# Prologue of a hybrid decoder layer: another loading order, eight early projection groups, later norms of the memory and sample rows

### Which function is being tuned?

```
h = _rmsnorm(x, g_mix)
proj = h @ w_in
q, k, v, g, glu_in, q_xa, gate_logits = jnp.split(proj, SPLITS, axis=-1)
...
a, gt = jnp.split(glu_in, 2, axis=-1)            # ga and gg, 1024 channels each
u = a * jax.nn.sigmoid(gt)
ext = jnp.concatenate([conv_buf.astype(u.dtype), u], axis=1)
y = lax.conv_general_dilated(ext, conv_w[:, None, :], (1,), 'VALID', ...) + conv_b
...
kv = (_rmsnorm(mem, g_mem) @ w_mem_kv)           # 256 memory rows
```

### Which lines change?

In tile 0, rows 0 to 3 are loaded first, then the block `ga0` in two halves (asked for after the root of row 1), then rows 4 to 7 once the first half has landed; the taps are asked for after the root of row 3, `gg0` after that of row 5, and `ga1` and `gg1` after that of row 7. The memory rows and the constants behind them wait until `gg0` has landed. TensorE forms the `ga` groups of the channel steps 0 to 3 ahead of `glu(0)`: three with the first 512 tokens once rows 0 to 3 are turned, the fourth after row 4 is turned, four with the other 512 tokens after row 7. VectorE copies all eight to SBUF (`gab`) between its scalings. The norms and turns of the memory and sample rows move from ahead of `conv(0)` to behind `conv(1)`, their roots on GpSimd to behind the tap matrices of step 2, and the sample's GLU rows from steps 1 and 3 to steps 2 and 3.

```diff
@@ TensorE, glu
                     for name, free in (("ga", d_out), ("gg", a_out)):
+                        if u == 0 and cc < 4 and name == "ga":
+                            continue
                         blk = P + (name, j)
@@ TensorE, ahead of glu(0)
             if u == 0:
-                for c in range(NC):
+                def ga_kept(m, hf):
...
+                    pe.wait_ge(whalf.s, whalf.at(blk))
+                    if m == 0:
+                        pe.wait_ge(a_norm.s, a_norm.at(P + ("h", 4 * hf + 3), "T"))
...
+                    group8(PS[b], lambda kc: w[:, kc, C(m)], lambda kc: actT[:, kc, H(hf)]).then_inc(mm.s, mm.hit(*key))
...
+                for c in range(4):
                     norm_T(P + ("h", c))
+                for m in range(3):
+                    ga_kept(m, 0)
+                norm_T(P + ("h", 4))
+                ga_kept(3, 0)
+                for c in range(5, NC):
+                    norm_T(P + ("h", c))
+                for m in range(4):
+                    ga_kept(m, 1)
@@ TensorE, steps
-                if u == 0 and cc == 0:
+                if u == 0 and cc in (2, 3):
+                    s_glu(cc - 2)
+                if u and cc == 0:
+                    s_conv_turn()
+                conv(cc)
+                if u == 0 and cc == 1:
                     for c in range(2):
                         norm_T(("mem", c))
                     s_turn(("s", "h"), hs0)
-                if u == 0 and cc in (1, 3):
-                    s_glu(cc // 2)
-                if u and cc == 0:
-                    s_conv_turn()
-                conv(cc)
@@ VectorE
+        def kept(m, hf):
+            key = ("p", 0, "ga", m, hf)
+            dve.wait_ge(mm.s, mm.at(*key))
+            dve.tensor_copy(gab[2 * m + hf], PS[BANK[key]]).then_inc(d_out.s, d_out.hit("p", 0, "ga kept", m, hf))
+
         for c in range(NC):
             scaled(("p", 0, "h", c), merged[:, c, :], rowg)
+            if 3 <= c < 7:
+                kept(c - 3, 0)
+        for m in range(4):
+            kept(m, 1)
@@ GpSimd, ahead of the steps
-        loads(1)
-        pool.dma_start(out=wtab, in_=taps).then_inc(tapld.s, tapld.hit("all"))
         pool.wait_ge(const.s, const.at("all"))
         for c in range(NC):
             root(("p", 0, "h", c), 0, NI["p", 0, "h", c])
+            if c == 1:
+                for half in range(2):
...
+                    pool.dma_start(out=wbuf[0][:, k, :], in_=wsrc(WB[0])[:, k, :], max_dma_last_dim=2048).then_inc(
...
             if c == 3:
-                loads(3)
+                pool.dma_start(out=wtab, in_=taps).then_inc(tapld.s, tapld.hit("all"))
+            if c == 5:
+                loads(1)
+        loads(3)
         pool.wait_ge(tapld.s, tapld.at("all"))
         pool.wait_ge(const2.s, const2.at("all"))
         tap_matrices(0, 0)
         tap_matrices(0, 1)
-        for c in range(2):
-            root(("mem", c), 0, NI["mem", c])
-        s_root(("s", "h"), 32)
@@ GpSimd, steps
                 if cc + 2 < 8:
                     tap_matrices(u, cc + 2)
+                if u == 0 and cc == 0:
+                    for c in range(2):
+                        root(("mem", c), 0, NI["mem", c])
+                    s_root(("s", "h"), 32)
@@ SyncE, loads
-        for c in range(1, NC):
+        for c in range(1, 4):
+            first_rows(c)
+        sp.wait_ge(whalf.s, whalf.at(WB[0]))
+        for c in range(4, NC):
             first_rows(c)
         for dst, src in ((flat(cvp), cvph), (chant, chan)):
             sp.dma_start(out=dst, in_=src).then_inc(const2.s, const2.hit("all"))
+        sp.wait_ge(wcast[1].s, wcast[1].at(WB[1]))
         for c in range(2):
             load_x(("mem", c))
```

More of the change, by code:

```diff
@@ L305, in program @@
     pT_s = [tile("pT_s%d" % i, [2, 128], BF16, at=at + 5632) for i, at in enumerate((r_at + 16384, td_at))]
+    kTm_at = place[0]
     kTm = tile("kTm", [8, NMEM], BF16)
     vaug = tile("vaug", [2, NH, HD + 1], BF16)
+    gab = [tile("gab%d" % i, [512], at=r_at + 28864 + 2048 * i) for i in range(4)]
+    gab += [tile("gab%d" % (4 + i), [512], at=kTm_at + 2048 * i) for i in range(4)]
     PS = [es.enter_context(nc.psum_tensor("ps%d" % i, [128, 512], F32)).ap() for i in range(8)]
@@ L329, in program @@
     wcast = [counter("wblock_cast%d" % i, 16) for i in range(NW)]
+    whalf = counter("first_block_half_cast", 16)
     xld = [counter("x_loaded%d" % i, 16) for i in range(2)]
@@ L748, in glu @@
                     for name, free in (("ga", d_out), ("gg", a_out)):
+                        if u == 0 and cc < 4 and name == "ga":
+                            continue
                         blk = P + (name, j)
                         w = wblock(blk)
-                        if cc == 0 and name == "ga":
+                        if u and cc == 0 and name == "ga":
                             pe.wait_ge(a_norm.s, a_norm.at(P + ("h", 4 * hf + 3), "T"))
@@ L805, in tensor_program @@
             if u == 0:
-                for c in range(NC):
-                    norm_T(P + ("h", c))
+                def ga_kept(m, hf):
+                    blk = P + ("ga", 0)
+                    w = wblock(blk)
+                    pe.wait_ge(whalf.s, whalf.at(blk))
+                    if m == 0:
+                        pe.wait_ge(a_norm.s, a_norm.at(P + ("h", 4 * hf + 3), "T"))
+                    key = P + ("ga", m, hf)
+                    b, s, v = bank(key, d_out, *P, "ga kept", m, hf)
+                    if v:
+                        pe.wait_ge(s, v)
+                    group8(PS[b], lambda kc: w[:, kc, C(m)], lambda kc: actT[:, kc, H(hf)]).then_inc(mm.s, mm.hit(*key))
+                    last_of[blk] = key
+                ring["ids"] = ALL
+                for c in range(4):
+                    norm_T(P + ("h", c))
+                for m in range(3):
[6 more added lines that the diff above has]
+                    ga_kept(m, 1)
             def s_glu(j):
@@ L1292, in scalar_program @@
                     gate(cc + 2)
-                if u == 0 and cc == 0:
-                    for c in range(2):
-                        turned(("mem", c), memT)
-                    s_turned(("s", "h"))
                 if u and cc == 0:
@@ L1305, in scalar_program @@
                     act.activation(flat(extn), PSB[BANK[key]][:, 0:512], AF.Copy).then_inc(a_out.s, a_out.hit(*key))
-                if u == 0 and cc in (1, 3):
-                    s_gate_row(("s", "gg", cc // 2), AF.Sigmoid, d_out, "s", "ga", cc // 2, rows=NS)
+                if u == 0 and cc in (2, 3):
+                    s_gate_row(("s", "gg", cc - 2), AF.Sigmoid, d_out, "s", "ga", cc - 2, rows=NS)
                 if u and cc == 0:
@@ L1321, in scalar_program @@
                         a_state.s, a_state.hit(*P, "halo kept", cc))
+                if u == 0 and cc == 1:
+                    for c in range(2):
+                        turned(("mem", c), memT)
+                    s_turned(("s", "h"))
                 if u == 0 and cc == 5:
@@ L1699, in vector_program @@
         ins.then_inc(d_state.s, d_state.hit("halo"))
-        dve.memset(vaug[:, :, :, HD:HD + 1], 1.0)
         dve.wait_ge(const.s, const.at("all"))
         dve.wait_ge(rowld.s, rowld.at(0))
+        def kept(m, hf):
+            key = ("p", 0, "ga", m, hf)
+            dve.wait_ge(mm.s, mm.at(*key))
+            dve.tensor_copy(gab[2 * m + hf], PS[BANK[key]]).then_inc(d_out.s, d_out.hit("p", 0, "ga kept", m, hf))
         for c in range(NC):
             scaled(("p", 0, "h", c), merged[:, c, :], rowg)
+            if 3 <= c < 7:
+                kept(c - 3, 0)
+        for m in range(4):
+            kept(m, 1)
         for u in range(NTILES):
@@ L1713, in gated @@
                     key = P + ("ga", cc, hf)
-                    dve.wait_ge(mm.s, mm.at(*key))
+                    if u or cc >= 4:
+                        ga = PS[BANK[key]]
+                        dve.wait_ge(mm.s, mm.at(*key))
+                    else:
+                        ga = gab[2 * cc + hf]
+                        dve.wait_ge(d_out.s, d_out.at(*P, "ga kept", cc, hf))
                     dve.wait_ge(a_out.s, a_out.at(*P, "gg", cc, hf))
@@ L1719, in gated @@
                     if last and hf:
-                        dve.tensor_tensor(tail[:, cc, :], PS[BANK[key]][:, 480:512], t[:, 480:512], ALU.mult)
+                        dve.tensor_tensor(tail[:, cc, :], ga[:, 480:512], t[:, 480:512], ALU.mult)
                     dve.tensor_tensor(uc[cc % 2][:, :, hf * 128:(hf + 1) * 128],
-                                      PS[BANK[key]].rearrange("p (n r) -> p r n", r=PH),
+                                      ga.rearrange("p (n r) -> p r n", r=PH),
                                       t.rearrange("p (n r) -> p r n", r=PH), ALU.mult).then_inc(d_out.s, d_out.hit(*key))
@@ L1765, in vector_program @@
             for cc in range(8):
[L1766 to L1770, removed]
                 if cc + 2 < 8:
                     gated(cc + 2)
```

(31 more changed lines are left out.)

### What did one profiled run look like?

The page is one execution under the profiler, slowest core; times in us unless marked ns, Lnnn a source line. Parts: engine busy times, 40 slices in busy tenths (PEclk is TensorE's granted clock), DMA queues, the critical chain, the costliest instruction groups (busy, mean ns, idle before and its releaser), DMA issues.

```text
span 1576.6 us, 29230 instructions; the slowest of 8 cores (1562.6 to 1576.6 us)
## 1 busy us (share of the span) xinstructions
PE 1447.2 (92%) x9563; PEld 763.5 (48%) x9718; DVE 818.5 (52%) x1474; ACT 640.8 (41%) x1134; POOL 566.4 (36%) x570
## 2 busy tenths in 40 slices
PE   2899989989999779999999898799899999999997
PEld 1455445454645444444444565354555555444443
DVE  2357676565653354444446356765565236434345
ACT  4222548463745254332443212667646124302102
POOL 2665566352254220101126476565524331000002
PEclk9899999999999989999999899999999999999999
DMA  9666794667688989998858363625355265735422
GB/s 233 124 119 110 115 198 79 156 127 158 148 158 187 179 197 193 191 171 155 143 137 192 103 142 65 127 68 80 54 121 88 41 134 77 111 57 78 73 36 114
DMA packets 168633, 198.63 MB, mean 126 GB/s; under 512 B 7662, under 2 KB 152302, under 8 KB 168314
## 3 DMA queue, kind: packets, MB, share of 16 engines
q0 software_dynamic: 92544, 106.31, 45.1%
q1 hardware_dynamic: 75946, 90.45, 19.0%
HBM read 265.68 MB, written 39.31 MB: 193 GB/s over the span
## 4 chain that ended last, share of the span: by engine, by line
PE 74%; DMA 10%; issue 4%; ACT 4%; DVE 4%; POOL 4%; SPq 0%; DVEq 0%; ACTq 0%; POOLq 0%
PE ps L495 61%; DMA srs<-S32s 4%; PE ps L777 3%; DMA wtab<-taps 2%; POOL Ab L2248 1%; DMA xres<-xp 1%; DMA wbuf<-w_in 1%; PE ps L598 1%; DMA S32s<-sret 1%; PE ps L998 1%; PE ps L1023 1%; PE ps L883 1%; PE ps L610 1%; POOL qT L2282 1%; PE ps L506 1%
## 5 line engine op out<-in xcount | busy, mean ns | idle before, releaser
L495 PE MATMUL ps<-actT,wbuf 128*128 128x512 bf16 x2237 | 510.3, 383 | 17.5 <-DMA wbuf<-w_in 7.1
L495 PE MATMUL ps<-wbuf,actT 128*128 128x512 bf16 x1477 | 346.4, 382 | 19.4 <-DVE merged L2099 11.7
L495 PEld LDWEIGHTS ps<-actT,wbuf 128*128 128x128 bf16 x2304 | 223.5, 99 | 279.2 <-issue 30.1
L495 PEld LDWEIGHTS ps<-wbuf,actT 128*128 128x128 bf16 x1536 | 146.6, 98 | 180.1 <-issue 24.7
L495 PE MATMUL ps<-wbuf,rT 128*128 128x512 bf16 x997 | 225.2, 381 | 2.0 <-issue 0.6
L2119 DVE SCALAR_TENSOR_TENSOR rT<-ps,ta 128x512 bf16<-128x512 f32 x128 | 88.3, 691 | 144.2 <-ACT ta L1556 144.2
L1556 ACT ACTIVATE ta<-ps 128x512 f32<-128x512 f32 x128 | 76.3, 597 | 203.2 <-PE ps L495 202.3
L495 PEld LDWEIGHTS ps<-wbuf,rT 128*128 128x128 bf16 x1024 | 98.2, 98 | 117.6 <-issue 5.7
L2248 POOL TENSOR_TENSOR Ab<-wtab,chant 128x1152 bf16<-128x1152 bf16 x64 | 133.4, 2119 | 52.8 <-PE ps L777 39.9
L2139 DVE TENSOR_TENSOR merged<-ps,merged 128x512 f32<-128x512 f32 x128 | 88.0, 690 | 108.1 <-PE ps L495 106.6
L1746 DVE TENSOR_TENSOR td<-ps,cs 128x512 f32<-128x512 f32 x128 | 79.7, 684 | 28.8 <-PE ps L495 21.6
(11 more groups left out here) (252 smaller groups left out, 2004.5 us busy)
## 6 DMA issues: line engine op xcount, KB each, us to landing
wbuf<-w_in POOLq DMA_DIRECT2D x40, 1024.0 KB, 13.5
S32s<-sret SPq DMA_DIRECT2D x32, 512.0 KB, 5.7
srs<-S32s SPq DMA_DIRECT2D x32, 512.0 KB, 6.3
wbuf<-w_up POOLq DMA_DIRECT2D x16, 1024.0 KB, 15.1
wbuf<-w_dn POOLq DMA_DIRECT2D x16, 1024.0 KB, 9.2
Kb<-ck POOLq DMA_DIRECT2D x16, 512.0 KB, 11.4
Vb<-cv POOLq DMA_DIRECT2D x16, 512.0 KB, 10.4
yp<-merged SPq DMA_DIRECT2D x16, 512.0 KB, 2.9
```

What stands on the lines that cost most here:

```text
L495: ins = pe.matmul(out, lhsT(kc), rhs(kc), start=kc == 0, stop=kc == 7)
```

### How long did it take before?

| | before |
|---|---|
| median of 3 runs | 1582.04 us (1578.23 to 1707.87) |
| the profiled execution | 1578.21 us |
| its span (slowest core, 4) | 1576.6 us |
| spans of the 8 cores | 1562.6 to 1576.6 us |
| PE busy | 1447.2 us, 92% |
| DVE, ACT, POOL busy | 818.5, 640.8, 566.4 us |
| chain that ended last | PE 74%, DMA 10%, issue 4%, ACT 4%, DVE 4%, POOL 4% |

### Faster or slower?

Run time went up by 1.9%.

The changed kernel took 1633.47 us (median of 4 runs, 1615.65 to 1791.73) beside 1590.37 for the kernel before; the ratio is 1.0192 [1.0101, 1.0282] (the medians hold runs in which half of the chip ran at a lower clock, and the ratio leaves these out). Beside the experiments it ran again: 1603.05 against 1581.41 us, ratio 1.0142 [1.0112, 1.0171]. The forecast was 1579 us, 1570 to 1587, so it missed.

What follows compares the result with a forecast made beforehand. TensorE was taken to bound the kernel, through its progress in the first 90 us. Gains of 3, 3.4 and 1.6 us less 6 for the later norm left some 2 us gained: 1579 us, range 1570 to 1587.

Steps and rivals of the forecast that it cites:

- Where the kernel is bound: Whole kernel: TensorE bounds it, so what counts is when it has done a given amount of work in the first 90 us.
- The sample row is turned 17.5 us after the first convolution step, conv(0), starts: Behind conv(0): GpSimd builds four tap matrices, 4 x 2.1 us, before three roots; TensorE has only 11.7 us of work meanwhile.
- The stall costs 6 us, 4 of them only moved: Later norm: 6 us lost on TensorE, 4 of them lost before between glu(2) and conv(0), the rest of 2 us new.
- The strongest way to a slower kernel: Ahead of conv(0): first product back a full 6 us after glu(2) ends, same stall at the memory rows behind it: 1586 us.
- The first early projection group (`ga`) near 23.5 us: Start of tile 0: row 3's copy stands behind row 4's square, whose load waits for half of ga0; before, 33.23 us.
- Its full rate (4.1 us): At conv(0): it may run at the full rate, 4.1 us for 5.7, counted as 1.6 us gained.
- Ten groups in 20 us, then the product's way back: Ahead of conv(0): 80 matmuls end at 61.5; product complete near 56, its return perhaps 8 us, conv(0) near 64.
- Two ga groups less to do, 3.4 us gained: At conv(0)'s start: two more groups are already done than before, worth 3.4 us.
- The chance of slower by over 2%, 1%: Whole kernel: 1% chance of slower by over 2%, 98% within 2%, 1% faster by over 2%.

### Why was the prediction wrong?

The main cause first. The change is slower because the memory and sample rows are normed behind conv(1), the second convolution step, where nothing hides their chain: TensorE waits 15 us there on every core. With that one part put back ahead of conv(0) the kernel took 1.0021 [1.0004, 1.0037] of the time before, against 1.0142 [1.0112, 1.0171] with it. The step of the prediction that failed is the length of this chain.

- **Where the kernel is bound: right.** The forecast said that TensorE's progress in the first 90 us decides. From the start of the fourth convolution step, conv(3), both kernels have done the same work; it came 19 us later by the median of the cores, and 1.4% of 1581 is 22 us.
- **The sample row is turned 17.5 us after the first convolution step, conv(0), starts: wrong, 29.5 us.** The forecast followed only GpSimd (four tap matrices at 2.1 us, then three roots) and let each scaling follow its root at once. GpSimd's part was nearly right: its last root ended at 88.8, 17.0 us after the start of conv(0), and one scaling (1.27) and one turn (0.58) behind it would have made about 19. What stood on VectorE was missing. It had the product of step 3 and the results of conv(1) ahead of the scalings, and began the first at 90.8, 2 us after the last root and 4 us after the root that this scaling needed. ScalarE had a share in that: it squared the three late rows ahead of the gate of step 3, and VectorE stood idle 3.06 us for that gate. The first scaling took 7.42 us instead of 1.27, because GpSimd was building the next four tap matrices. The second, the sample row's and the turn followed in series, 3.1 us. With GpSimd held back until the scalings were done both took 1.28 us, the wait was 8.8 us instead of 15.0, conv(3) came 6.4 us earlier, and the ratio was 1.0057.
- **The stall costs 6 us, 4 of them only moved: wrong, 15.0 us,** and behind it comes a slower stretch: the granted clock was 0.50 from 91 to 98 us (1.2 of 2.4 GHz) with TensorE idle, and the 32 matmuls behind the turns took 8.69 us, against 7.07 for the next 32. The forecast took the wait ahead of conv(0), where the turns had stood, as one that the move would do away with. That wait was 2.4 us in idle time before, for three turns that need 1.6 us of work, and in the changed kernel TensorE waited 3.3 us there all the same (2.7 to 5.9 over the cores), for the product to come back. So nothing was moved; a wait was added. The strongest way to a slower kernel that the forecast named, a product that comes back 6 us after TensorE is ready for it, came true only in part and is not the cause: it was 3.3 us late on the slowest core, and with the memory norm put back and the loading order left as changed the whole loss was 0.2%.
- **The first early projection group (`ga`) near 23.5 us: wrong, 25.7 to 32.1.** Mechanism right, size wrong: the copy of the fourth row (row 3) does stand behind the square of row 4, and row 4 behind half of the block ga0. On the slowest core that half was asked for at 13.8 and landed at 21.7, row 4 took 7.2 us more and was there at 29.0. The DMA engines were 38% busy from 12 to 18 us on that core and 52 to 84% on the others, where all had been full before: the held loads left a gap. The last row was copied at 48.6 instead of 41, and conv(0) started at 66.3 to 72.2 instead of 64. Its full rate (4.1 us) came on three of the eight cores; the others took 5.4 to 6.9.
- **Ten groups in 20 us, then the product's way back: right in sum.** The 80 matmuls took 19.6 us. From the store's issue to the start of conv(0) it took 6.4 us, where 8 were forecast. The product was complete at 65.4 instead of 56; 7.6 of these 9.4 us are the late last row. `uc` now reads two tiles in SBUF, and its first instruction, begun at 60.7, took 3.71 us for 1.07, to 1 us behind the end of the tap matrices at 63.4; since the second half's gate ended only at 64.0, this cost about 0.3 us.
- **Two ga groups less to do, 3.4 us gained: given back.** They thinned out just the stretch that should have covered the memory chain: 16 matmuls between conv(0) and conv(1) instead of 32. The chain took 29.5 us from the start of conv(0) with 16 matmuls there, and 28.2 with 32 when the norm alone was moved, so the work taken out did not shorten it. With the norm put back the gain was there: conv(0) started 5.7 us later than before and conv(3) only 2.0. Moving the norm alone, in the kernel before with these groups still in their place, cost 10.2 us of waiting and a ratio of 1.0054; its first scaling was held up too, 6.04 us for 1.27.
- **The chance of slower by over 2%, 1%.** The measured ratio is under 1.02 in both measurements, 1.0192 and 1.0142, but the interval of the first reaches 1.028. The range, 1570 to 1587, was too narrow for a chain of which only one engine had been followed.

The Trainium skill, page "SBUF — State Buffer", section "SBUF: two separate sides", says that VectorE and GpSimd share one pair of ports as an exclusive lock, and that a VectorE instruction with two SBUF inputs is kept out for the whole length of a GpSimd instruction that reads SBUF. The scaling has two such inputs (`xin` and `growm`); had it waited only for the tap matrix then running, that would be at most 2.1 us. The trace agrees in kind and not in size: the scaling took 6.15 us longer than the undisturbed one, to the end of all the tap matrices in the row.

What stays open: why the median prologue loss shrinks later in some profiles (in the kernel with the tap matrices held back from 13.7 us at conv(3) to 3.9 us at the end of the profiled run, its fastest; by the ratio it is 9 us), and what makes the clock of one pair of cores fall. The kernel before had such a pair as well, in one run of 1619 us; whether it comes more often with the change was not tried.

### What carries over to other kernels?

Before a small chain over several engines is moved behind other work, follow it through every engine's program order at the new place, not only through the engine that looks slowest: what stands ahead of it in each queue is its price, and what the critical engine has left to do there is its cover. Work taken out of the stretch that is to be the cover gains nothing: here it only lengthened the wait. And when a tile moves from PSUM to SBUF, or a VectorE step with two SBUF inputs moves in time, look at what GpSimd runs at that moment.

### What did the runs show of the hardware?

- A VectorE instruction with two SBUF inputs that met a row of back-to-back GpSimd instructions with SBUF inputs (tap matrices, 2.1 us each) ended only about 1 us behind the whole row, not behind the one then running: 7.42 us for 1.27 (6.04 with the memory norm moved alone), and 3.71 for 1.07 on the product `uc`. With one of its two inputs in PSUM the product took 1.07 us amid the same tap matrices. It works the other way too: a 128x1 GpSimd operation took 0.92 us instead of 0.22 while VectorE multiplied two SBUF tiles.
- Loads that wait for another load's landing left the DMA engines idle: on the slowest core their share was 0.38 from 12 to 18 us and 0.34 from 30 to 36 in the changed kernel (0.38 to 0.84 and 0.27 to 0.85 over the eight cores), 1.05 and 1.08 before. With the second half of the rows no longer held it was 0.98 to 1.01 from 12 to 18.
- One pair of cores was granted 0.82 and 0.83 from 1000 to 1200 us in one run of the changed kernel and 0.97 or 0.98 when it was measured again. Another pair had 0.954 and 0.964 over a whole run of it, and a pair in the kernel before 0.948 and 0.946.
